# The residual x1 stays on chip between the output projection and the feed-forward up projection, and the second norm moves beside them

**Profile.** One profiled execution on the slowest core, in us unless ns is written; L12 is line 12 of the kernel. 1 busy time (PEld: TensorE's weight loads), 2 busy tenths in 40 slices (PEclk: granted clock), 3 DMA queues, 4 the chain that ended last, 5 costly groups with the idle time before them and its releaser, 6 DMA issues.

```text
span 2762.3 us, 39783 instructions; the slowest of 8 cores (2741.7 to 2762.3 us)
## 1 busy us (share of the span) xinstructions
PE 2256.1 (82%) x14512; PEld 1276.8 (46%) x14512; DVE 1238.4 (45%) x1970; ACT 757.0 (27%) x1157; POOL 480.4 (17%) x519
## 2 busy tenths in 40 slices
PE   1589887788667678999914999999999979999961
PEld 1345445555444444555502555555555535555530
DVE  1349678886446553432222555555555540111012
ACT  3321246554223233330065222222222210000015
POOL 1111368885000000440000000000000000000000
PEclk9579989999888898999956999999999989999985
DMA  9999766767666665889543333333333314555536
GB/s 250 150 191 177 154 122 129 145 128 181 150 149 132 137 136 142 199 211 228 158 151 66 62 61 61 61 61 61 62 61 61 62 44 110 120 118 117 114 101 228
DMA packets 188606, 348.81 MB, mean 126 GB/s; under 512 B 44160, under 2 KB 139136, under 8 KB 188032
## 3 DMA queue, kind: packets, MB, share of 16 engines
q0 software_dynamic: 50304, 180.38, 37.1%
q1 hardware_dynamic: 138112, 165.90, 20.1%
HBM read 447.52 MB, written 73.79 MB: 189 GB/s over the span
## 4 chain that ended last, share of the span: by engine, by line
PE 66%; DMA 11%; DVE 10%; ACT 6%; issue 5%; SPq 1%; POOL 1%; POOLq 0%; DVEq 0%; ACTq 0%
PE psbig L1690 28%; PE psbig L1778 14%; PE psbig L724 8%; PE psbig L1460 5%; PE psbig L1450 5%; DMA arena<-wmod 3%; DMA arena<-q_D 3%; PE psbig L1437 1%; DVE arena L518 1%; DVE arena L519 1%; DVE arena L517 1%; ACT arena L1599 1%; DMA arena<-x_T 1%; ACT arena L1585 1%; DMA arena<-ssmc 1%
## 5 line engine op out<-in xcount | busy, mean ns | idle before, releaser
L1690 PE MATMUL psbig<-arena 128*128 128x512 bf16 (+1 forms) x4224 | 764.0, 344 | 22.4 <-DMA arena<-wupa 22.4
L1690 PEld LDWEIGHTS psbig<-arena 128*128 128x128 bf16 x4224 | 413.8, 98 | 372.8 <-issue 25.9
L1778 PE MATMUL psbig<-arena 128*128 128x480 bf16 (+1 forms) x2112 | 382.9, 345 | 21.7 <-DMA arena<-wdown 21.7
L724 PE MATMUL psbig<-arena 128*128 128x480 bf16 (+1 forms) x1536 | 329.4, 373 | 10.3 <-DMA arena<-wgs 6.7
L1778 PEld LDWEIGHTS psbig<-arena 128*128 128x128 bf16 x2112 | 207.1, 98 | 197.5 <-issue 24.5
L1702 ACT ACTIVATE arena<-psbig,arena 128x1280 f32<-128x1280 f32 x88 | 125.0, 1420 | 596.5 <-PE psbig L1690 596.5
L724 PEld LDWEIGHTS psbig<-arena 128*128 128x128 bf16 x1536 | 158.7, 105 | 150.1 <-issue 54.9
L1794 DVE SCALAR_TENSOR_TENSOR arena<-psbig,arena 128x384 f32<-128x384 f32 (+1 forms) x96 | 37.8, 435 | 360.4 <-PE psbig L1778 360.4
L1585 ACT ACTIVATE arena<-arena 128x5120 bf16<-128x5120 f32 x8 | 35.7, 4460 | 573.3 <-DMA arena<-x_T 573.3
L1722 DVE SCALAR_TENSOR_TENSOR arena<-psbig,arena 128x159 f32<-128x159 f32 x88 | 33.7, 383 | 352.3 <-ACT arena L1702 352.3
L475 PE MATMUL psbig<-arena 128*128 128x480 bf16 (+1 forms) x864 | 158.3, 344 | 0.0
(11 more groups left out here) (210 smaller groups left out, 2774.7 us busy)
## 6 DMA issues: line engine op xcount, KB each, us to landing
arena<-wmod POOLq DMA_DIRECT2D x96, 512.0 KB, 11.8
arena<-wupa POOLq DMA_DIRECT2D x44, 512.0 KB, 5.4
arena<-wupb POOLq DMA_DIRECT2D x44, 512.0 KB, 5.4
arena<-x_T SPq DMA_DIRECT2D x8, 2560.0 KB, 9.9
arena<-wdown POOLq DMA_DIRECT2D x32, 512.0 KB, 8.3
sg_T<-arena SPq DMA_DIRECT2D x64, 240.0 KB, 5.7
arena<-sg_T SPq DMA_DIRECT2D x64, 240.0 KB, 4.5
x_T<-arena SPq DMA_DIRECT2D x64, 240.0 KB, 2.1
```

The costliest lines, as they stand in the source:

```text
L724: ins = e.matmul(bank(b)[:, :n], lhsT=wv[:, k, :], rhs=xm3[:, k, t0:t0 + n], start=(k == 0), stop=(k == 15))
L1690: ins = e.matmul(psbig[:, base + c0:base + c1], lhsT=wv[:, k, :], rhs=xm2v[:, k, c0:c1], start=(k == 0), stop=(k == 15))
L1778: ins = e.matmul(bank(T % 8)[:, :n], lhsT=w3[k // 16][:, k % 16, :], rhs=act_res3[:, k, t0:t0 + n], start=(k == 0), stop=(k == 43))
```

**Starting point.**

| what | value |
| --- | --- |
| time, 3 runs | 2771.18 us (2767.39 to 2772.21) |
| the profiled execution: its time, and the span of its slowest core | 2763.79 us, 2762.3 us |
| mean granted TensorE clock | 0.91 to 0.92 on all cores |
| TensorE busy / VectorE / ScalarE / GpSimd | 82% / 45% / 27% / 17% |
| output projection (L1460), 768 matmuls | 138.6 us busy; 3.2 us idle before it, for the merge on GpSimd (L1410) |
| up projection (L1690), 4224 matmuls | 764.0 us; 1494.3 us on |
| first evictions of the up projection (L1702) | 1505.57 us (first half), 1514.22 us (second) |
| idle of TensorE before L1607 (sums of the norm) / before L1690 | 77.9 us / 22.4 us |
| square of a norm block on ScalarE (L1585) / TensorE's sums of it | 4.4 us / 4.4 us, four times |
| a row of the first norm on ScalarE (L332) | 1151 ns (1024 tokens) and 494 ns (256) |
| DMA in the merge and the projection, 1157 to 1299 us | 222 GB/s |

**Computes.**

```python
def layer_forward(x, mod, p, h0_re, h0_im, rope, ctx_kv):
    sh1, sc1, g1, sh2, sc2, g2 = mod
    xm = rmsnorm(x, p['norm_mix_g']) * (1.0 + sc1) + sh1
    out, k, v, h_re, h_im = mixer(xm, p, h0_re, h0_im, rope, ctx_kv)
    x = x + g1 * out
    xm2 = rmsnorm(x, p['norm_ffn_g']) * (1.0 + sc2) + sh2
    x = x + g2 * conv_ffn(xm2, p)
    return x, k, v, h_re, h_im
# in mixer:
    z = z * jax.nn.sigmoid(z @ p['w_glu'])
    merged = jax.nn.sigmoid(g_s) * (y_ssm @ p['w_ssm_o']) + jax.nn.sigmoid(g_a) * (o @ p['w_attn_o'])
    return merged @ p['w_out'], k, v, h_re, h_im
# in conv_ffn:
    h = xm @ p['w_up']
    h = hp[:, :T] * w[0] + hp[:, 1:T + 1] * w[1] + hp[:, 2:] * w[2] + p['conv_b']
    a, b = jnp.split(h, 2, axis=-1)
    return (jax.nn.silu(a) * b) @ p['w_down']
```

**Patch.**

- x1 has 16 rows of its own in on-chip memory. x is loaded into them, eleven rows during the merge and five at the start of the projection; the projection's evictions add to them in place. They are still stored to `x1_T`, a whole row at a time, as the down projection reads it there.
- ScalarE squares each x1 tile as it is made, and TensorE sums it two tiles later (3 matmuls of ones more in each of the 16 rows). The projection has 5 banks in place of 8, the sums 3.
- After the last tile come the three roots; then VectorE and ScalarE make `xm2` one row at a time, and the first up block, both halves of it, takes each row as it is ready.
- Stage G and the barriers after F and after G are gone. GpSimd fetches the weights of H when slots of the ring come free. The first waits of the merge and of the projection are for a third of the tokens each.
- The addresses in on-chip memory move to make room.

```diff
+        XROW = [Q1 + 5120 + 1280 * i for i in range(5)] + [X0 + 5760] + [X0 + 13312, X0 + 14592] + [EX - 512 + 1280 * i for i in range(3)]
+        XROW += [Q1 + 1280 * i for i in range(4)] + [X0 + 8192]
+        xrow = [Region(a, 1280).take(1280) for a in XROW]
+
+        rn = Region(X0, 5760)
+        sq2s = [rn.take(480, BF16) for _ in range(4)]
+        rstd2 = rn.take(NTOK)
+        tmp2 = [rn.take(NTOK) for _ in range(2)]
+        s_fxr = [sem("s_fxr%d" % g) for g in range(4)]
+        s_x1s = sem("s_x1s")
+        s_fsq = sem("s_fsq")
+        s_fps = sem("s_fps")
+        s_frt = sem("s_frt")
+        s_fsc = sem("s_fsc")
+        s_xm2 = sem("s_xm2")
         glu_t = [(m, ti) for m in range(8) for ti in range(3)]
         mrg_t = [(m, ti) for m in range(16) for ti in range(3)]
         NGL = len(glu_t)
...
-            while ring["load"] < endF:
-                wload(e)
-            barrier(e, "pool")
...
                                            start=(k == 0), stop=(k == 7))
                         ins.then_inc(s_fmm, 1)
                         T += 1
-            e.wait_ge(s_fdve, NGL)
             for b in range(8):
                 wS = wuse(e, 8)
                 wA = wuse(e, 8)
                 for mi in range(2):
-                    for t0, n in TB:
+                    for ti, (t0, n) in enumerate(TB):
                         for wv, src in ((wS, z2src), (wA, ob3)):
+                            if b == 0 and mi == 0 and src is z2src:
+                                e.wait_ge(s_fdve, NGL - 2 + ti)
...
-            e.wait_ge(s_fpool, NMG)
-            for m in range(16):
-                wv = wuse(e, 16)
-                for t0, n in TB:
-                    room(T)
-                    for k in range(16):
-                        ins = e.matmul(bank(T % 8)[:, :n], lhsT=wv[:, k, :], rhs=msrc[:, k, t0:t0 + n], start=(k == 0), stop=(k == 15))
-                    ins.then_inc(s_fmm, 1)
-                    T += 1
-            barrier(e, "pe")
+
+            def sums(i):
+                m, ti = mrg_t[i]
+                n = TB[ti][1]
+                e.wait_ge(s_fsq, i + 1)
+                e.matmul(bank(5 + ti)[:, :n], lhsT=ones_b, rhs=sq2s[i % 4][:, :n], start=(m == 0), stop=(m == 15)).then_inc(s_fps, 1)
+
+
+            for i, (m, ti) in enumerate(mrg_t):
+                t0, n = TB[ti]
+                if ti == 0:
+                    wv = wuse(e, 16)
+                if m == 0:
+                    e.wait_ge(s_fpool, NMG - 2 + ti)
+                if i >= 5:
+                    e.wait_ge(s_fdve, FO + 2 * (i - 4))
+                for k in range(16):
+                    ins = e.matmul(bank(i % 5)[:, :n], lhsT=wv[:, k, :], rhs=msrc[:, k, t0:t0 + n], start=(k == 0), stop=(k == 15))
+                ins.then_inc(s_fmm, 1)
+                if i >= 2:
+                    sums(i - 2)
+            sums(NMG - 2)
+            sums(NMG - 1)
...
+            for i, (m, ti) in enumerate(mrg_t):
+                t0, n = TB[ti]
+                e.wait_ge(s_fdve, FO + 2 * (i + 1))
+                if i >= 4:
+                    e.wait_ge(s_fps, i - 3)
+                e.activation(out=sq2s[i % 4][:, :n], in_=xrow[m][:, t0:t0 + n], func=ACT.Square).then_inc(s_fsq, 1)
+            for ti, (t0, n) in enumerate(TB):
+                r = rstd2[:, t0:t0 + n]
+                e.wait_ge(s_fps, NMG - 2 + ti)
+                e.activation(out=r, in_=bank(5 + ti)[:, :n], func=ACT.Ln, scale=1.0 / D, bias=EPS).then_inc(s_frt, 1)
+                e.wait_ge(s_frt, 2 * ti + 1)
+                e.activation(out=r, in_=r, func=ACT.Exp, scale=-0.5).then_inc(s_frt, 1)
+            for k in range(16):
+                for ci, cols in enumerate((colsA, colsB)):
+                    e.wait_ge(s_fsc, 2 * k + ci + 1)
+                    e.activation(out=cols(xm2v[:, k, :]), in_=cols(tmp2[k % 2]), func=ACT.Identity, bias=sh2[:, k, ci:ci + 1]).then_inc(s_xm2, 1)
 
         def dve_F(e):
...
-                if i < nF:
-                    e.wait_ge(s_fpool, NMG)
-                else:
-                    e.wait_ge(s_fst[i % nF], 16 * (i // nF))
+                t0, n = TB[ti]
+                e.wait_ge(s_fmm, FO + i + 1)
+                e.wait_ge(s_fxr[m // 4], 64)
+                x = xrow[m][:, t0:t0 + n]
                 for ci, cols in enumerate((colsA, colsB)):
-                    e.scalar_tensor_tensor(out=cols(stage6[i % nF][:, :n]), in0=cols(bank(T % 8)[:, :n]), scalar=g1[:, m, ci:ci + 1],
-                                           in1=cols(aux6[T % nF][:, :n]), op0=ALU.mult, op1=ALU.add).then_inc(s_fdve, 1)
-            barrier(e, "dve")
+                    e.scalar_tensor_tensor(out=cols(x), in0=cols(bank(i % 5)[:, :n]), scalar=g1[:, m, ci:ci + 1], in1=cols(x),
+                                           op0=ALU.mult, op1=ALU.add).then_inc(s_fdve, 1)
+            e.wait_ge(s_frt, 6)
+            for k in range(16):
+                if k >= 2:
+                    e.wait_ge(s_xm2, 2 * (k - 1))
+                for ci, cols in enumerate((colsA, colsB)):
+                    e.scalar_tensor_tensor(out=cols(tmp2[k % 2]), in0=cols(xrow[k]), scalar=a2v[:, k, ci:ci + 1], in1=cols(rstd2),
+                                           op0=ALU.mult, op1=ALU.mult).then_inc(s_fsc, 1)
 
         def sp_F(e):
...
-                fills.append((din["xT"][:, m, t0:t0 + n], n))
+
+            def xload(m):
+                e.dma_start(out=xrow[m], in_=din["xT"][:, m, :]).then_inc(s_fxr[m // 4], 16)
+
             for i in range(NST):
                 e.wait_ge(s_stg[i], 16 * len(range(i, stg["sp"], NST)))
-            for j in range(len(fills) + nF):
+            for j, (src, n) in enumerate(fills):
                 if j >= nF:
-                    p = j - nF
-                    e.wait_ge(s_fdve, p + 1 if p < FO else FO + 2 * (p - FO + 1))
-                    if p >= FO:
-                        i = p - FO
-                        m, ti = mrg_t[i]
-                        t0, n = TB[ti]
-                        e.dma_start(out=x1_T[m * 128:(m + 1) * 128, t0:t0 + n], in_=stage6[i % nF][:, :n]).then_inc(s_fst[i % nF], 16)
-                if j < len(fills):
-                    src, n = fills[j]
-                    e.dma_start(out=aux6[j % nF][:, :n], in_=src).then_inc(s_fax[j % nF], 16)
-            for i in range(nF):
-                e.wait_ge(s_fst[i], 16 * len(range(i, NMG, nF)))
+                    e.wait_ge(s_fdve, j - nF + 1)
+                e.dma_start(out=aux6[j % nF][:, :n], in_=src).then_inc(s_fax[j % nF], 16)
+
+                p = j - NGL - nF
+                if p >= 0 and p % 8 == 0 and p // 8 < 11:
+                    xload(p // 8)
+                if p == 4:
+                    for name, t in (("convw", convw_f), ("convb", convb), ("bmL", bmL), ("bmR", bmR)):
+                        e.dma_start(out=t, in_=flat(name)).then_inc(s_hc, 16)
+
+            e.wait_ge(s_fdve, FO)
+            for m in range(11, 16):
+                xload(m)
+            for m in range(16):
+                e.wait_ge(s_fdve, FO + 6 * (m + 1))
+                e.dma_start(out=x1_T[m * 128:(m + 1) * 128, :], in_=xrow[m]).then_inc(s_x1s, 16)
...
+
+        def pool_H(e):
+            while ring["load"] < endH:
+                wload(e)
+            barrier(e, "pool")
+
+        def sp_H(e):
             barrier(e, "sp")
 
+        def pe_H(e):
+
+            w0 = [wuse(e, 16) for _ in range(2)]
+            for k in range(16):
+                e.wait_ge(s_xm2, 2 * (k + 1))
+                for h in range(2):
+                    for c0, c1 in ((0, 512), (512, 1024), (1024, NTOK)):
+                        ins = e.matmul(psbig[:, 2048 * h + c0:2048 * h + c1], lhsT=w0[h][:, k, :], rhs=xm2v[:, k, c0:c1], start=(k == 0), stop=(k == 15))
+                    if k == 15:
+                        ins.then_inc(s_hmm, 1)
+            for m in range(1, 44):
+                for h in range(2):
...
+
+            e.wait_ge(s_x1s, 256)
+            for m in range(44):
+                for h in range(2):
+                    cm = m + 44 * h
+                    e.wait_ge(s_hmm, 2 * m + h + 1)
```

More of the change, by code:

```diff
@@ L1382, in build @@
         s_fax = [sem("s_fax%d" % i) for i in range(nF)]
-        s_fst = [sem("s_fst%d" % i) for i in range(nF)]
+        XROW = [Q1 + 5120 + 1280 * i for i in range(5)] + [X0 + 5760] + [X0 + 13312, X0 + 14592] + [EX - 512 + 1280 * i for i in range(3)]
[12 more added lines that the diff above has]
+        s_xm2 = sem("s_xm2")
         glu_t = [(m, ti) for m in range(8) for ti in range(3)]
@@ L1388, in build, with dve_make_a2 @@
         FO = NGL + 2 * NMG
+        rh = Region(Q1, ARENA - Q1)
+        xm2_at = XM0
+        xm2v = Region(XM0, 10240).take(16 * NTOK, BF16).rearrange("p (k t) -> p k t", k=16)
+        act_res = rh.take(44 * NTOK, BF16)
+        act_res3 = act_res.rearrange("p (k t) -> p k t", k=44)
+        conv_at = rh.at
+        accs = [rh.take(NTOK), rh.take(NTOK)]
+        tls = [rh.take(160) for _ in range(2)]
```

(107 more changed lines are left out.)

5 lines of the change are left out of this document (removed).

**Effect.** New time over old: 0.9706, so faster.

| | before | after |
| --- | --- | --- |
| ratio of the times, 95% interval | 1 | 0.9706 (0.9679 to 0.9733) |
| executions counted | 2760 to 2772 us | 2682.6 to 2689.0 us |
| the profiled execution: its time, and the span of its slowest core | 2763.79, 2762.3 us | 2682.6, 2681.1 us |
| mean granted TensorE clock | 0.912 to 0.916 | 0.924 to 0.929 |

The kernel is 2.9% faster, 81 us of 2769 (74 to 89 by the interval). Two of the first four executions, 3004 and 3057 us, had one die at a mean granted clock of about 0.8, and they and their like are left out of every number here.

What follows compares the result with a forecast made beforehand. The prediction took TensorE's idle wait for a norm that nothing overlaps, between projection and up matmuls, as the cost to remove. Its terms, 99 - 8.7 + 3 - 3 = 90 us saved, gave 2681 us, range 2665 to 2700.

Steps and rivals of the forecast that it cites:

- the path from the projection to the end of the first up block: From last projection eviction to end of first up block: 38 us instead of 137.4, so 99 saved.
- its term for the DMA load of the merge: Merge: eleven x rows (7.2 MB) load there with DMA already 0.86 busy; 3 us charged for late weights or gates.
- The tail of table load and roots: After the last projection tile: eviction, square, sum, table load and six short ScalarE activations, with hand-overs some 7 us.
- the feed of 16 rows: First up block, rows from VectorE and ScalarE: 26 us at VectorE's pace, up to 34 if clock falls; 29 taken.
- 2 to drain: End of the first up block, after the 16 rows are fed: 2 us added to the path.
- The clock: Row feed of the first up block: a row's six matmuls take 1.07 us at full clock, 2.1 at half; feed up to 34.
- The sums: Projection: 48 more matmuls, one sixteenth of its columns, cost 8.7 us, all on TensorE's path.
- finer waits: End of the merge: waiting for smaller parts gives back about 3 us.

Runs made afterwards that it cites:

- the one pass: Changed kernel with squares and sums after the projection, first up block waiting for all 16 rows, barrier and late up weights back; 2721 to 2724 us.
- the four blocks on chip: As the kernel with those three parts undone, and the norm again in four blocks of 320 tokens, reading x1 on chip; 0.9997 of the kernel before.

**Why the prediction was nearly right.**

The forecast was 2681 us, 90 us saved; 81 were measured (74 to 89). Its largest term, the path from the projection to the end of the first up block, had the right size, partly by two errors that cancelled; its term for the DMA load of the merge was too small.

**The main cause.** Before, TensorE stood 117.5 us between projection and up projection for a norm that worked in four serial blocks. From there to the end of the up projection the change saves 95.6 us, and taking it apart gives each piece its size:

| piece | us |
| --- | --- |
| one pass of wide operations in place of four serial blocks | 43 |
| squares and sums under the projection | 21.2, less 8 that the projection grows |
| x1 not stored and reloaded, and no barrier between | 13 |
| first up block fed row by row | 11.7 |
| barrier behind the norm and late weights | 6.3 |

The first and third rows are estimates. Between the one pass and the four blocks on chip 48.8 us were measured, and between those and the kernel before 7.5; but squaring x1 on chip in 64 pieces took 23.4 us, against 17.8 in the kernel before, and these 5.6 us are moved from one row to the other.

With the norm put back into four blocks, the sums behind it, the rows not fed and the barrier back, but x1 still on chip, the kernel took 0.9997 of the time of the kernel before (0.9976 to 1.0018). So staying on chip by itself brought nothing here: the slower squares and the merge, which took 147.1 us to the projection in place of 141.0 with x rows loaded in it, ate what the trip to memory gave. It may bring more where fewer rows are loaded in the merge; no run tried that.

**The path from eviction to the end of the first block: right in size.** Forecast were 38 us in place of 137.4, 99 saved. Measured were 39.3 us from the last projection matmul to the second up block, and 95.6 saved with the cost behind it. The tail of table load and roots was set at 7 us and the feed of 16 rows at 29. The tail took 9.6 with the first row in it and the feed 24.8, since VectorE set the pace at 1.59 us a row: 34.4 in place of 36. That makes up for part of the next term.

**"2 to drain": too small.** That is the term for the time from the last row to the end of the path. Both halves of the first block end together, so none of their banks is free when the second block could start: from the start of its last matmul to that of the next went 4.9 to 5.0 us on all eight cores (4.7 of them idle on core 4), and then the second block ran at a mean clock of 0.90 over 17.6 us (core 4). By that clock, an estimate, a tenth of 17.6 us, 1.8, comes to the 4.9: 6.7 us in place of 2. In the kernel whose first block took its halves one after the other this wait was absent. The kernel before paid for the clock in its first block instead (0.84 to 0.92 over 17.6 us), which the forecast had counted there and not here.

**The clock: no cost in the feed.** The forecast left up to 34 us for the feed if the clock fell. It did fall, to 0.50 by the end of the gap, and TensorE was behind in the first rows; but it was back at 1.00 some 6 us after the feed's start and caught up, as a row takes it 1.24 us there and VectorE 1.59. With the squares and sums put behind the projection, so that TensorE did nothing but the sums for 30 us, the feed took the same 24.7 us.

**The sums: right.** Forecast were 8.7 us; the projection grew from 138.3 to 146.4 us wherever nothing else disturbed it, 8.1.

**The merge: the main miss.** The forecast gave 3 us back for finer waits and took 3 for the eleven x rows, nothing on balance. Measured was a loss of 5.6 us from the merge's start to the projection's, against which the step ahead of the merge gave back 1.9, which fits the finer wait there, though no run undid it alone. The median landing of a gate tile on core 0 went from 4.3 to 6.3 us, and single ones of 10 to 13 us got into the chain; late gates held up VectorE and GpSimd, GpSimd asked later for the weights of the merge, and TensorE waited for those, up to 5.9 us on a core. With only four of the rows loaded in the merge, the merge was back at 138.4 us, the finer wait at its end then did give its 2.1 us, and the kernel took 0.9678 of the time before (0.9643 to 0.9713), 89 us saved. Both of the forecast's terms were thus real; the one for the DMA load was set at 3 us, and with seven of the rows moved out of the merge 7.7 came back: a DMA share of 0.86 was read as room for more. Of the 9 us by which the forecast was too good, the merge with its waits has 3.7, the path of the first block 3.4 and the weights ahead of the down projection 1.8.

**Left open.** The step from the last up matmul to the down projection was 1.8 us longer on the mean of the cores after (23.5 in place of 21.7). It was 21.4 to 22.6 in the other kernels, so it may be the spread of the weight load that ends there; no run looked at it alone.

**What to carry to other kernels.**

When a serial stage is taken off the path, split its time first: here the memory trip was worth some 13 us and the short operations in serial blocks some 43, so the shape of the work mattered more than where its data lay. A transfer moved out of one stage lands in another: look at the time to landing of that stage's own loads against how far ahead they are issued, not at whether the DMA share is below one. And when a block is fed row by row into two accumulators, both come free at once, so the next block needs a third place or staggered ends.

**What the runs showed that was not expected.**

- More DMA load in the merge first cost nothing and then up to 9 us. Before, it took 138.3 or 138.4 us on every core at 200 to 203 GB/s; with four x rows in it 138.3 to 138.6 at 222 to 223; with eleven 139.4 to 147.5 at 236 to 249. Within the last kernel neither the rate nor the DMA share says which core suffers: core 4, at 249 GB/s and 0.94, lost 1.1 us, and core 6, at 236 and 0.90, lost 8.2, as a longer merge spreads the same bytes.
- A gap of 9 us was enough for the granted clock to fall to the lower level (1.2 GHz). With TensorE then busy without a pause from 1396.7 us it was back at 2.4 GHz by 1403, and the pauses of 0.35 us between the later rows did not make it fall again. After the pause of 4.7 us at the end of the feed it was low once more (0.53 over the next 3.6 us) and then 1.00.
- The memory trip that the kernel before made ahead of the norm (10.5 MB each way) showed in its chain with only 11.9 us, as the later blocks were loaded while the first was worked on. Taking it away shortened the stretch by just 7.5 us, since squaring x1 from its separate rows cost 5.6 us more.
